# State-space preparation rebuilt: powers by rows, sine tables and output powers made in one go

## The edit

The input weights b come from the host already repeated by rows, and the powers of a are transposed once (four 128x128 transposes, job `axt`), stored to DRAM and read back as rows broadcast over 16 partitions each. GpSimd then forms the input weights in the layout that is stored, so the sixteen `wt` jobs, ScalarE's copies of them and their stores are gone. The tables are made from their angles: GpSimd reduces 4*t*angle to part of a turn, and ScalarE takes two sines, a square and an affine map per round, at the start of the kernel; five of the eight tables lie in tiles that later stages use. The powers times f are made once on VectorE (24 operations), and the output powers of a round take six GpSimd operations on 128x640 values. The lag jobs stand at other places of TensorE's list, and in the rotating banks.

```diff
-KL_AFTER = {2: 1, 7: 2, 11: 3, 15: 4}          # lag jobs behind which MLP job
-SIDE_WT = {1: 5, 3: 6, 5: 7}
-SIDE_KL = {2: 5, 4: 6}
+KL_AFTER = {1: 3, 4: 4, 8: 5, 11: 6, 15: 7}
...
-            "ro0", "ro1", "ada6", "rr0", "rr1", "mu", "g1", "var",
-            "wo0.0", "wo0.1", "ada7", "wt0.0", "wt0.1", "wo0.2", "ada8", "wo0.3", "kl0", "ada9", "ms1", "wt1.0", "wt1.1"]
+            "ro0", "ro1", "ada6", "rr0", "rr1", "mu", "g1", "kl0", "var",
+            "wo0.0", "wo0.1", "ada7", "kl1", "wo0.2", "ada8", "wo0.3", "kl2", "ada9", "ms1"]
...
# GpSimd, tables: eight rounds of doubling in place of which
+            for k in range(8):
+                pool.tensor_tensor(angle..., turn4[...], steps64..., ALU.mult).then_inc(s("angle"), 1)
+                pool.tensor_scalar(spare, angle, ROUND, None, ALU.add).then_inc(s("angle"), 1)
+                pool.tensor_scalar(spare, spare, ROUND, None, ALU.subtract).then_inc(s("angle"), 1)
+                pool.tensor_tensor(angle, angle, spare, ALU.subtract).then_inc(s("angle"), 1)
...
# GpSimd, one round
             for k in range(8):
-                if k:
-                    job_wait(pool, f"wt{k - 1}.1")
-                ... 13 operations: copy b, three times (multiply by a_re; by a_im in two halves; add)
+                pool.wait_ge(s("rows_in"), 32 * (k + 1))
+                step(pool.tensor_tensor(x_part, x_b[:, :, ::-1, :], x_pow[:, :, 1:2, :].broadcast_to([P, 8, 2, 64]), ALU.mult))
+                step(pool.tensor_tensor(x_b, x_b, x_pow[:, :, 0:1, :].broadcast_to([P, 8, 2, 64]), ALU.mult))
+                step(pool.tensor_tensor(x_b[:, :, 0, :], x_b[:, :, 0, :], x_part[:, :, 0, :], ALU.subtract))
+                step(pool.tensor_tensor(x_b[:, :, 1, :], x_b[:, :, 1, :], x_part[:, :, 1, :], ALU.add))
                 if k:
                     job_wait(pool, f"kl{k - 1}")
                     pool.wait_ge(s("wout_out"), 16 * k)
+                pool.dma_start(win_d[k], tabw[:, 1024:2048]).then_inc(s("win_out"), 16)
+                ... loads of the next round's power rows and of c
-                ... 19 operations: f times c, four times (multiply, multiply in two halves, add)
+                step(pool.tensor_tensor(out_re, c_re, by_re, ALU.mult))
+                step(pool.tensor_tensor(out_im, c_re, by_im, ALU.mult))
+                step(pool.tensor_tensor(c_part, c_im, by_im, ALU.mult))
+                step(pool.tensor_tensor(out_re, out_re, c_part, ALU.add))
+                step(pool.tensor_tensor(c_part, c_im, by_re, ALU.mult))
+                if k < 7:
+                    pool.wait_ge(s("win_out"), 16 * (k + 1))
+                    pool.dma_start(tabw[:, 1024:2048], a["s5_b"][k + 1]).then_inc(s("rows_in"), 16)
+                step(pool.tensor_tensor(out_im, out_im, c_part, ALU.subtract))
...
# ScalarE, in the squares of the first norm, ahead of its root
+                if n == 0:
+                    for k in range(2):
+                        table_sines(k)
+                    job_wait(act, "axt")
+                    act.activation(rowed, ps("axt")..., ACT.Copy).then_inc(s("s5a"), 1)
+                    act.dma_start(pw_d..., rs...).then_inc(s("rows_out"), 16)
+                    table_sines(2)
                 if with_root:
                     root(f"ms{n}")
+                if n == 0:
+                    table_cosines((0, 1, 2))
...
# ScalarE, behind the first norm's shift
+            for k in range(3, 8):
+                table_sines(k)
+            table_cosines(range(3, 8))
...
# VectorE
             ada_acc(0)
+            s5_powers()
             for k in range(1, 4):
                 ada_acc(k)
...
# TensorE
             ada(0)
             mean_squares(0)
-            for k in range(1, EARLY_ADA):
+            ada(1)
+            begin("axt")
+            pe.wait_ge(s("power_rows"), 12)
+            for j in range(4):
+                last = pe.transpose(ps("axt")[:, P * j:P * j + P], by_row[:, P * j:P * j + P], ident[:, :])
+            end(last)
+            for k in range(2, EARLY_ADA):
                 ada(k)
```

## What the kernel has to compute

```python
dt  = exp(log_step);  mag = exp(lr*dt)
a   = mag*cos(li*dt) + i*mag*sin(li*dt)          # 2 directions x 64 groups x 64 states
f   = (a - 1) / lambda                           # scales the input weights b
# every direction:  h[t] = a*h[t-1] + f*b*u[t],  y += Re(c*h)
```

## Baseline

| Engine | busy us | share |
|---|---|---|
| TensorE (PE) | 1181.8 | 97% |
| weight load (PEld) | 1113.0 | 91% |
| VectorE (DVE) | 856.5 | 70% |
| ScalarE (ACT) | 531.9 | 44% |
| GpSimd (POOL) | 434.5 | 36% |

### One profiled run, no edit

How to read it: one execution, slowest core, us unless ns; L and a number is a source line. 1 busy time by engine, 2 the same in 40 slices (tenths; PEclk the granted TensorE clock), 3 DMA queues, 4 the chain that set the end, 5 groups by cost and what they waited for, 6 DMA issues and landing times.

```text
span 1222.1 us, 24460 instructions
## 1 busy us (share of the span) xinstructions
PE 1181.8 (97%) x10684; PEld 1113.0 (91%) x10684; DVE 856.5 (70%) x953; ACT 531.9 (44%) x675; POOL 434.5 (36%) x575
## 2 busy tenths in 40 slices
PE   6899999999999987999999999999999999999998
PEld 5786788999899977999999999898889999999998
DVE  5699898877679489847896343758885566666633
ACT  2130243543234254436454333466488535444331
POOL 7999689999989526400000001000000031000000
PEclk9899999999999999999999999999999999999999
DMA  9982777988887565374655455444333454545541
GB/s 346 395 329 104 243 257 263 360 301 324 324 313 269 213 234 194 119 256 152 233 181 188 159 205 181 160 143 145 132 136 129 151 182 164 195 154 203 190 159 66
DMA packets 112122, 258.18 MB, mean 211 GB/s; under 512 B 5120, under 2 KB 8848, under 8 KB 111888
## 3 DMA queue, kind: packets, MB, share of 16 engines
q1 hardware_dynamic: 83056, 196.18, 45.1%
q10 hardware_dynamic: 25504, 46.81, 10.8%
q0 software_dynamic: 3456, 13.63, 2.9%
HBM read 241.93 MB, written 14.68 MB: 210 GB/s over the span
## 4 chain that ended last, share of the span: by engine, by line
PE 69%; POOL 15%; issue 2%; DVE 1%; ACT 0%; DMA 0%; DVEq 0%; POOLq 0%
PE bank L1987 69%; POOL tabw L741 6%; POOL tabw L738 3%; POOL prep L746 3%; POOL tabw L746 1%; POOL tabw L777 1%; POOL tabw L779 0%; DMA prep<-in_s_bc 0%; POOL tabw L758 0%; PE bank L2560 0%; POOL s_wout L794 0%; DVE h_in L1408 0%; POOL memory_kv L774 0%; ACT prep L1076 0%; ACT ada_slot_split L919 0%
## 5 line engine op out<-in xcount | busy, mean ns | idle before, releaser
L1987 PE MATMUL bank<-squares_split,ring_split 128*128 128x256 f32 x1056 | 299.4, 284 | 0.0
L1987 PEld LDWEIGHTS bank<-squares_split,ring_split 128*128 128x128 f32 x1056 | 203.4, 193 | 0.0
L1380 DVE SCALAR_TENSOR_TENSOR ada_acc<-ada_slot,cact,ada_acc 128x512 f32<-128x512 f32 x150 | 134.8, 899 | 5.1
L1987 PE MATMUL bank<-ada_slot_split,ring_split 128*128 128x256 f32 x432 | 122.3, 283 | 0.0
L1432 DVE TENSOR_TENSOR ring_split<-ring,ada_slot_split 128x2048 fp32r<-128x2048 f32 (+1 forms) x31 | 70.1, 2264 | 55.8 <-ACT ada_slot_split L919 55.8
L1987 PE MATMUL bank<-big_split,ring_split 128*128 128x256 f32 x352 | 99.5, 283 | 0.0
L831 POOL TENSOR_TENSOR y_cat<-y_cat,tmp 128x512 f32<-128x512 f32 x8 | 10.7, 1339 | 235.8 <-DVE tmp L1891 235.8
L817 POOL TENSOR_TENSOR squares<-squares 128x512 f32<-128x512 f32 x4 | 5.5, 1384 | 240.7 <-ACT squares L1137 194.5
L1987 PE MATMUL bank<-big_split,ada_slot_split 128*128 128x256 f32 x296 | 84.9, 287 | 0.0
L1987 PEld LDWEIGHTS bank<-ada_slot_split,ring_split 128*128 128x128 f32 x432 | 82.9, 192 | 0.0
L1432 DVE TENSOR_TENSOR ring_split<-ring,tabw_split 128x2048 fp32r<-128x2048 f32 x22 | 50.4, 2291 | 41.3 <-ACT tabw_split L919 41.3
(11 more groups left out here) (440 smaller groups left out, 3865.6 us busy)
## 6 DMA issues: line engine op xcount, KB each, us to landing
ring<-in_w_fc SPq DMA_DIRECT2D x32, 2048.0 KB, 8.8
ada_slot<-in_ada_w ACTq DMA_DIRECT2D x20, 2048.0 KB, 11.3
ring<-in_w_in SPq DMA_DIRECT2D x18, 2048.0 KB, 8.3
ring<-in_w_ffn_gate SPq DMA_DIRECT2D x5, 2048.0 KB, 7.9
ring<-in_w_ffn_up SPq DMA_DIRECT2D x5, 2048.0 KB, 7.8
ring<-in_w_ffn_down SPq DMA_DIRECT2D x5, 2048.0 KB, 7.9
ring<-in_w_out SPq DMA_DIRECT2D x4, 2048.0 KB, 8.2
ring<-in_w_branch SPq DMA_DIRECT2D x3, 2048.0 KB, 8.0
```

The source lines that it names most:

```text
L1380: stt(acc, w[:, slab, :], cact[:, slab:slab + 1], acc, ALU.mult, ALU.add)\
L1987: return pe.matmul(*args, skip_group_check=True, **kw)
```

## On the chip

New time over old: 1.030, so slower.

The changed kernel takes 1260.15 us (1255.44 to 1260.82) against 1223.63 us: 1.030 times the time before, with a 95% interval of 1.027 to 1.034. It is slower by 36.5 us, and the time lies outside the predicted range.

What follows compares the result with a forecast made beforehand. TensorE, busy 97% of the span, was taken to bound the kernel where the change acts. 1223.6 - 15.5 (net removed work) + 1.5 (start) + 2 (waits for GpSimd) gave about 1211 us, 1198 to 1228 in 8 of 10 cases.

Steps and rivals of the forecast that it cites:

- The removed work: TensorE's queue: eight pairs of transposing jobs removed, 16.6 us; four transposes added, about 1 us; net gain about 15.5 us.
- fewer operations for VectorE to hold up: GpSimd's rounds in the MLP: the reason given for counting only 2 us in all of TensorE waiting at lag jobs.
- its rounds at 18 to 26 us: GpSimd after the change: a round's ten operations sum to an estimated 18 to 26 us, plus some microseconds for loads.
- the 2 us that the prediction added for this: MLP lag jobs, about 22 us apart with one product buffer: TensorE may wait for GpSimd, 2 us in all.
- 1 to 2 us were forecast: Kernel start: VectorE's added power operations, 6 to 7 us, partly fill its idle time and delay by 1 to 2 us.
- VectorE's added operations at 0.2 to 0.3 us each: Kernel start: 24 small operations between the first two modulation weight slabs and four before, 6 to 7 us in all.
- these loads only as waits of GpSimd: GpSimd's rounds: loads it now waits for add some microseconds to a round's 18 to 26 us.

## Review

### Why the prediction was wrong

The prediction was 1211 us; the kernel took 1260.15 us. The main cause: GpSimd's few long operations held up VectorE, which made TensorE wait (32.7 us for VectorE between 160 us and the end of the MLP, before 2.7 us). With GpSimd's ten operations of a round replaced by memsets, and every load and job kept, the kernel took 1228.8 us; with the operations on the table angles replaced as well, 1218.6 us.

**The removed work was right.** The sixteen transposing jobs were put at 16.6 us of TensorE's time, 15.5 us net of the four transposes that come in. With GpSimd's two-input operations replaced by memsets and the added loads cut short, TensorE was busy for 1166.1 us in place of 1181.8 us, 15.7 us less at a mean granted clock of 0.99 in both, and the kernel took 1202.1 us, 20.9 us under the kernel before. That kernel leaves out needed work, so it is no target; but it has the lag jobs at their new places, and these cost nothing that shows. (The 20.9 us are more than the net gain. It also does without what GpSimd's smaller operations cost VectorE before the change, 0.94 us for an operation that takes 0.75 us beside memsets; that this is the difference was not tried.)

**The step that failed: "fewer operations for VectorE to hold up".** The prediction looked at GpSimd as the engine that suffers, counted its rounds at 18 to 26 us and asked whether a lag job would wait for them. For the opposite, GpSimd holding up VectorE, it had no term and gave no reason why there should be none. The rounds took 22 to 30 us with their waits for loads (the prices it used, 0.7 to 1.1 us for 256 elements per partition, sum to 19 to 30 us for the 6912 of a round, not 18 to 26). TensorE waited for GpSimd for 2.1 us, no more than the 2.5 us before, so the 2 us that the prediction added for this did not arise. The hold runs the other way too, and that way hit the engine that matters. A VectorE operation of 0.76 us took 2.9 us beside a 128x1024 operation of GpSimd and 4.5 us beside three 128x640 ones in a row; the mean rose from 0.94 to 1.63 us between 160 and 330 us. GpSimd's busy time there fell from 162 to 129 us. Fewer and longer operations were the worse neighbour: with the same arithmetic cut into four pieces each, and a wait behind every piece, VectorE's mean was 0.88 us, with GpSimd busy for 140 us. That kernel took 1309.3 us, since then GpSimd's rounds fell behind and TensorE waited for them for 80.7 us.

The Trainium skill, SBUF — State Buffer, section "SBUF: two separate sides", says that the port pair shared by VectorE and GpSimd is an exclusive lock held for a whole instruction, and that the other engine blocks. The trace agrees where one instruction stands beside one: VectorE's accumulations on 128x512 values end about 0.55 us after GpSimd's operation, whether they took 2.9 or 1.65 us. It goes further than the page in the 4.5 us: that operation of VectorE started 0.22 us before the first of three GpSimd operations and stood through all three.

**Where the 36.5 us arise.** 10.2 us at the start, where 1 to 2 us were forecast: the forecast took VectorE's added operations at 0.2 to 0.3 us each and left the slabs of modulation weights at their old pace. The added operations are nearly harmless: with the angles' two-input operations replaced by memsets the first dense product started at 38.71 us, against 47.04 us with them and 36.85 us before the change. Then, between 160 us and the end of the MLP, TensorE waits for VectorE for 32.7 us (2.7 us before). By the first norm of the S5 stage the delay is 34.5 us, first before, then changed (start us, length us, from the chains that ended last), and hardly more is added to the end:

```profile
427.25 1.77 DVE rstd L1390
```

```profile
461.75 1.77 DVE rstd L1382
```

The sum 10.2 - 16.6 + 30 gives 23.6 of these 34.5 us and leaves some 11 us. TensorE itself was slower in this stretch. From the product that starts at 168.54 us (before: 158.29 us) to that norm it was busy for 258.4 us, before 263.9 us: 5.5 us less, although 16.6 us of work were gone. Windows from 160 to 330 us, before and then changed (length, then busy us of PE, PEld, DVE, ACT and POOL, and the granted clock before the DMA share and GB/s):

```profile
160.00:330.00 170.00, 165.26 (x1540) 156.93 (x1539) 135.28 (x138) 70.75 (x86) 162.00 (x186) 0.98 0.88 313
```

```profile
160.00:330.00 170.00, 134.29 (x1040) 125.10 (x1039) 160.94 (x115) 57.49 (x69) 128.72 (x92) 0.86 0.85 281
```

The granted clock is 0.86 in the mean, before 0.98. After TensorE had waited 4.7 us and then 4.2 us, the second time until 221.65 us, split products passed from a pace of 0.12 us to one of 0.21 us (starts at 222.19 and 222.31 us, and at 222.58 and 222.79 us). The granted clock was 1.00 (2.4 GHz) until 222.3 us and 0.50 (1.2 GHz) from 222.6 us. That the 11 us are this is argued from the rows, not tried alone.

**A second cost lay hidden behind the first.** In the changed kernel every round loads 512 KB of repeated rows and 512 KB of b. With VectorE still held, cutting these loads to 32 KB each from the second round on gave 1258.5 us, a gain of 1.7 us that is within the scatter. With the holds gone, the same cut moved the time from 1218.6 to 1202.1 us: there a weight panel landed after 18.4 us with the loads and after 11.7 us without. (The 18.4 us come from an execution of 1225.6 us, slower than the median of its kernel.) The prediction counted these loads only as waits of GpSimd.

### What to carry to other kernels

Before work is merged into fewer and longer GpSimd operations, look at what VectorE does beside them and compare its operation alone with its mean there; a busy share of GpSimd that falls says nothing about that. Pieces with waits between them helped VectorE here, but GpSimd's own deadline left no room for them. And when a cost is taken away and less comes back than it was worth, ask which load or engine was next in line: here taking the loads away gave 1.7 us (within the scatter) or 16.5 us, depending on the holds.

### What the runs showed of the hardware

GpSimd's operations on one tensor and constants disturbed VectorE far less than those on two tensors. While GpSimd ran the two additions of a constant on 128x512 values (15.62 to 19.02 us in the changed kernel), seven chained two-input operations of VectorE on 64 or 128 values took 0.22 to 0.29 us and two others 0.62 and 0.51 us; beside GpSimd's two-input operations that followed, the next two took 1.29 and 1.01 us, on 128 values where 0.29 us is usual. Beside GpSimd's memsets VectorE's accumulation kept its 0.75 us.

How long after GpSimd's end a held operation of VectorE ended went with its own size: 0.15 us for an operation on 128x128 values (at 21.57 us), 0.29 us for one of 128x256 (at 225.95 us), 0.55 us for 128x512 and 2.2 us for a split of 128x2048 (at 199.83 us). So a held operation still had most of its own work to do when GpSimd's had ended. It was not only operations with two inputs: VectorE's operation on one tensor of 128x512 values and a column of scalars took 1.73 us in the mean between 160 and 330 us, and 0.48 us beside memsets. And GpSimd stood in its turn: a 128x1024 operation of 2.4 us took 4.6 us at 232.69 us.
